# Low parts of six up-weight pairs per PEER layer on GpSimd, and an earlier place for three low parts of the gating unit's output projection

**Trace summary.** How to read it: one execution, slowest core, us unless ns; L and a number is a source line. 1 busy time by engine, 2 the same in 40 slices (tenths; PEclk the granted TensorE clock), 3 DMA queues, 4 the chain that set the end, 5 groups by cost and what they waited for, 6 DMA issues and landing times.

```text
span 2941.2 us, 50075 instructions
## 1 busy us (share of the span) xinstructions
PE 2906.0 (99%) x20826; PEld 2729.2 (93%) x20826; DVE 2238.8 (76%) x3655; ACT 1648.3 (56%) x2521; POOL 260.5 (9%) x233
## 2 busy tenths in 40 slices
PE   9999999999999999999999999999999999999999
PEld 9999999999999999999988888889999998888888
DVE  6887887887788747899766667776769986666676
ACT  5575654566545456556555555556545565555554
POOL 0010001010101001640000000000147000000000
PEclk9999999999999999999999999999999999999999
DMA  7773577775267544557976667655455688666673
GB/s 251 274 261 112 180 271 276 277 271 194 90 251 286 201 172 167 180 180 263 318 249 229 220 224 252 224 193 199 171 187 187 218 305 267 230 233 231 235 244 129
DMA packets 153681, 654.40 MB, mean 222 GB/s; under 512 B 10508, under 2 KB 77648, under 8 KB 78960
## 3 DMA queue, kind: packets, MB, share of 16 engines
q1 hardware_dynamic: 97744, 584.99, 56.8%
q10 hardware_dynamic: 55296, 64.76, 6.5%
q0 software_dynamic: 416, 1.45, 0.2%
HBM read 616.55 MB, written 34.61 MB: 221 GB/s over the span
## 4 chain that ended last, share of the span: by engine, by line
PE 81%; DVE 13%; DMA 3%; ACT 2%; issue 1%; DVEq 0%; ACTq 0%; SPq 0%
PE ps L642 13%; PE ps L632 9%; PE ps L634 9%; PE ps L633 9%; PE ps L637 8%; PE ps L639 8%; PE ps L638 8%; PE ps L643 7%; DVE w_lo L1662 4%; DMA gates<-at 3%; PE ps L842 2%; PE ps L716 1%; PE ps L719 1%; PE ps L717 1%; DVE at L2222 1%; DVE raw L1657 1%
## 5 line engine op out<-in xcount | busy, mean ns | idle before, releaser
L1662 DVE TENSOR_TENSOR w_lo<-raw,w_hi 128x1024 fp32r<-128x1024 f32 x933 | 1140.1, 1231 | 461.6 <-ACT w_hi L1191 460.1
L1191 ACT ACTIVATE w_hi<-raw 128x1024 fp32r<-128x1024 f32 x1000 | 1048.2, 1055 | 540.3 <-PE ps L643 151.4
L632 PE MATMUL ps<-h_hi_lo,w_hi 128*128 128x256 f32 x3248 | 903.3, 278 | 6.6 <-DVE w_lo L1662 5.3
L633 PE MATMUL ps<-h_hi_lo,w_hi 128*128 128x256 f32 x3248 | 894.0, 275 | 0.0
L634 PE MATMUL ps<-h_hi_lo,w_lo 128*128 128x256 f32 x3248 | 893.9, 275 | 0.0
L632 PEld LDWEIGHTS ps<-h_hi_lo,w_hi 128*128 128x128 f32 x3248 | 624.0, 192 | 11.0 <-issue 6.9
L633 PEld LDWEIGHTS ps<-h_hi_lo,w_hi 128*128 128x128 f32 x3248 | 624.3, 192 | 0.3 <-issue 0.2
L634 PEld LDWEIGHTS ps<-h_hi_lo,w_lo 128*128 128x128 f32 x3248 | 624.4, 192 | 0.0
L637 PE MATMUL ps<-w_hi,at 128*128 128x512 f32 x1024 | 388.4, 379 | 1.9 <-DVE at L2240 1.9
L638 PE MATMUL ps<-w_lo,at 128*128 128x512 f32 x1024 | 388.1, 379 | 0.0
L639 PE MATMUL ps<-w_hi,at 128*128 128x512 f32 x1024 | 388.1, 379 | 0.0
(11 more groups left out here) (299 smaller groups left out, 3799.6 us busy)
## 6 DMA issues: line engine op xcount, KB each, us to landing
raw<-in_peer_u SPq DMA_DIRECT2D x128, 1024.0 KB, 5.0
raw<-in_peer_v SPq DMA_DIRECT2D x128, 1024.0 KB, 5.0
raw<-in_ffn_gu SPq DMA_DIRECT2D x87, 1024.0 KB, 4.8
raw<-in_ada_w SPq DMA_DIRECT2D x48, 1024.0 KB, 4.9
raw<-in_ffn_down SPq DMA_DIRECT2D x44, 1024.0 KB, 4.8
gates<-at ACTq DMA_DIRECT2D x32, 1024.0 KB, 6.5
at<-gates ACTq DMA_DIRECT2D x24, 1024.0 KB, 6.2
raw<-in_w_in SPq DMA_DIRECT2D x16, 1024.0 KB, 4.7
```

The source lines that it names most:

```text
L632: e.matmul(o, lhs[0], rhs[0], start=start, stop=False)
L633: e.matmul(o, lhs[0], rhs[1], start=False, stop=False)
L1191: e.activation(whi[:, u % NPAIR, :], raw(k, half), ACT.Copy).then_inc(hi_done.hit(u), 1)
L1662: e.tensor_tensor(wlo[:, m % NPAIR, :], raw(k, half), whi[:, m % NPAIR, :].bitcast(FP), ALU.subtract).then_inc(w_lo_dve.hit(m), 1)
```

**Timings so far.**

| | before |
|---|---|
| time, median of 3 runs | 2946.6 us (2944.89 to 2947.31) |
| the profiled execution's own time | 2943.01 us |
| its span in the profile | 2941.2 us |
| TensorE busy (page, part 1) | 2906.0 us, 99% of the span |
| VectorE busy | 2238.8 us, 76% |
| ScalarE busy | 1648.3 us, 56% |
| GpSimd busy | 260.5 us, 9% |
| TensorE's granted clock, mean | 0.996 |
| chain that ended last: TensorE, VectorE | 81%, 13% |

**Computes.**

```python
def sgu_mixer(h, w_in, b_in, ln_g, ln_b, w_s, b_s, w_out):
    z = jax.nn.gelu(h @ w_in + b_in)
    u, v = jnp.split(z, 2, axis=-1)
    v = layernorm(v, ln_g, ln_b)
    ...
    return (u * s) @ w_out                      # 256 x 3072 @ 3072 x 1024

def peer_ffn(h, w_query, sub_keys, expert_u, expert_v):
    ...                                         # top 16 of 16 x 16 candidates: expert_idx, gates
    u = expert_u[idx]                           # (tokens, 8 * 16, 1024)
    a = jax.nn.gelu(jnp.einsum('tkd,td->tk', u, xb)) * g
    return jnp.einsum('tk,tkd->td', a, expert_v[idx])
```

**Patch.** Of the up-weight pairs 11 to 32, which were all VectorE's, the pairs 18, 20, 22, 24, 26 and 28 become GpSimd's in both PEER layers: 12 units per layer, each by two operations on 128x512. In the gating unit's output VectorE makes the low parts up to unit 8 before it waits for the update of tile 0; before, it made those up to unit 5 there, and unit 6 and the next ones behind that update.

```diff
@@ -147,7 +147,8 @@
         add(("peer_u", l), u, NPOOL - 7, "p", 7)
-        add(("peer_u", l), u, NPAIRS - NPOOL, "v", NPOOL)
+        for i in range(NPOOL, NPAIRS):
+            add(("peer_u", l), u, 1, "p" if NTOP < i < NTOP + NBUILD and (i - NTOP) % 2 else "v", i)
@@ -1701,7 +1702,8 @@
             def out_project(q, key, K, scale, gains=None, c=None):
                 for m in range(KT):
-                    w_lo_upto(unit[key, 0] + ((m + 1) * K - 1) // BLK + NPAIR)
+                    together = max(m, 1) if key == "sgu_out" else m
+                    w_lo_upto(unit[key, 0] + ((together + 1) * K - 1) // BLK + NPAIR)
                     s = scale if isinstance(scale, float) else scale[:, m:m + 1]
                     w.wait_ge(*out_after(c, key, K, m))
```

**Estimate beforehand.** The prediction took VectorE to bound the gate stages, with TensorE nearly full. Two layers at 17.2 us (30.8 - 13.6) lose 34.4 us, less 2.1 us gives +32, rounded to +30: 2977 us, range 2962 to 2990.

**After the run.** Slower: a run takes 0.91% more time than it did.

The changed kernel takes 2973.58 us (median of 4 runs, 2971.89 to 2978.95) where the kernel before, timed beside it, takes 2946.95 us (4 runs, 2944.89 to 2950.24): a ratio of 1.0091 with a 95% interval of [1.0078, 1.0104]. It is 26.6 us slower. The profiled execution took 2972.32 us, its span is 2970.5 us.

What follows compares the result with a forecast made beforehand.

Steps and rivals of the forecast that it cites:

- main step: Gate stages: each GpSimd operation holds up VectorE's back-to-back two-input operations for about its own length, 34.4 us more in both layers.
- VectorE sets the pace in the gate stage, and what it loses the kernel loses: Gate stage: VectorE busy 92.49 of 93.00 us in layer 0; a slower VectorE delays all behind by the whole amount.
- The float16 one-hots wait as the float32 additions do: Gate stage: VectorE's two-input one-hots wait for GpSimd's operation in flight, like the query stage's additions (0.41 to 1.59 us).
- its strongest way to a gain: Gate stage: float16 one-hots run undisturbed, TensorE's 4.1 and 2.1 us idle go: 2940.4 us; chance of faster 0.12.
- What one subtraction of GpSimd costs: Gate stage: each of 24 GpSimd operations per layer costs VectorE about its length, 1.28 us; 30.8 us per layer.
- What VectorE is relieved of: Gate stage: 12 low parts per layer at 1.135 us each leave VectorE, 13.6 us less work.
- The hole in the gating unit's output: Around the first update of x: TensorE idles 2.06 us, of which nearly all should go; counted as 2.1 us gained.
- for the edges: Whole sum: the forecast loss of +32 us was rounded down to +30 us.

**Why the prediction was right in its main step, and where it missed.**

The main cause of the measured 26.6 us is that operations of GpSimd and VectorE's two-input operations shut each other out, in the stage of the gate products, where VectorE sets the pace without a gap. With GpSimd's low parts alone, and the gating unit's output as before, the kernel took 2972.68 us against 2945.94 us; with as many subtractions on GpSimd whose results nobody uses, and all of VectorE's work kept, it took 2996.54 us. In both, one-hots that take 1.22 us in the profile take 2.30 us beside a GpSimd subtraction.

- **VectorE sets the pace in the gate stage, and what it loses the kernel loses: right.** VectorE is busy for 107.49 of 108.00 us of the stage after the change, and TensorE waits there 11.4 us for one-hots. Each stage grew by 13.9 us, 27.9 us in both; with the smaller differences outside the stages, 26.0 us were left at the end of the profiled run once the scatter ahead of the stages is taken off. That 93.92 us became 107.87 us with ten low parts fewer on VectorE shows that the lost time is in waits inside the instructions, which a profile shows as busy time.
- **The float16 one-hots wait as the float32 additions do: right.** The prediction had only additions of 0.41 to 1.59 us in the query stage to go by; its strongest way to a gain, that float16 operations run undisturbed, did not come about. The Trainium skill's page "SBUF — State Buffer" says in its section "Who interferes with whom" that a VectorE instruction with two SBUF inputs contends with a GpSimd instruction that reads SBUF, and in its section "SBUF: two separate sides" that of two such instructions whichever starts first has the shared port pair for the whole instruction while the other is blocked. The traces agree in kind: 2.30 against 1.22 us for VectorE, 2.09 against 1.28 us for GpSimd.
- **What one subtraction of GpSimd costs: the right mechanism, the term too large.** The prediction took its length in the profile, 1.28 us, so 30.8 us per layer for 24 of them. The run whose GpSimd results nobody uses gives 25.3 / 24 = 1.05 us each, 25.3 us per layer. So about 0.2 us of the 1.28 us cost VectorE nothing. By the "whole instruction" of the Trainium skill's page "SBUF — State Buffer", section "SBUF: two separate sides", the price would be the whole 1.28 us, if the profile's length is the instruction's; here the measurement decides.
- **What VectorE is relieved of: the term too large.** The prediction counted 12 low parts, 13.6 us. The chain that ended last leaves VectorE behind the one-hots of the 15th of 16 groups, not, as the prediction had it, the last ones: before the change those of the 16th end 6.9 us later, beside TensorE's work. From the first one-hots to the end of those of the 15th group VectorE makes 11 low parts after and 21 before, 10 fewer, 11.35 us. So 25.3 - 11.35 = 13.95 us in layer 0, where 13.95 us were measured and the prediction had 17.2 us (layer 1: 25.7 - 11.35 = 14.4, measured 13.9 us).
- **The hole in the gating unit's output: mis-sized.** The prediction expected nearly all of TensorE's 2.06 us of idle time around the first update of `x` back. By the stretch that holds it, the earlier low parts gave 0.9 us, and with them alone the time did not differ (ratio 1.0002 [0.9992, 1.0011]). The step that failed is that the low part was all that TensorE waited for. The wait for a low part (1.8 us) turned into one for the update of `x` (0.9 us). The code gives the reason: the third column tile takes the bank of tile 0, as six banks go round and the two joined tiles and four tiles of `z` have taken all six, and the update frees it.
- **Not foreseen: the granted clock of TensorE.** After it had waited 2.29 us for the one-hots of the 15th group, its 32 products took 3.12 us where they had taken 2.01 us, and the stretch behind the stage of layer 0 was 1.5 us longer. The same stretch of layer 1 was 0.5 us shorter all the same, since before the change TensorE waited 1.9 us there for the first gates to come back from memory, after it not at all. Another 1.8 us came back in the last 15 us of the run, most of it where 32 short products took 3.60 us after the change and 4.82 us before it; the granted clock of the 5 us around them was 1.00 and 0.81. What brings the clock down stays open: with GpSimd's low parts alone TensorE waited even longer, 3.88 us, for the one-hots of the 15th group of layer 0, and the 32 products behind that wait took 2.01 us at a granted clock of 1.00.

The sum was +30 us against a measured +26.6 us. That it came so near is in part luck: two terms of the gate stage were each too large, by 5.5 and 2.3 us per layer, and since they have opposite signs, 2.3 us of error cancelled in each layer; and another 2 us went off by rounding down "for the edges", for which the prediction gave no row.

**What to carry to other kernels.**

Before work is moved from VectorE to GpSimd, look at what VectorE does at that moment: beside the searches of the query stage the subtractions kept their 1.28 us, and a search for the maxima of 256 values took 0.41 to 0.43 us every time; beside VectorE's two-input operations each subtraction took 1.05 us from VectorE. GpSimd needs two of them for one low part, and so cost VectorE 2.1 us to save it 1.135 us. Whether one-input operations would be spared in the gate stage as well, no run tested. An instruction that is longer than elsewhere, with another engine's instruction beside it, is a wait that the profile counts as busy time; a second copy of the suspected work whose result nobody uses measures its price without the hand-over. And in front of a wait that is to be removed, look for what would end last in its place.

**What the runs showed of the hardware.**

- The price goes by the length of GpSimd's operation: 1.08 us for 128x512 and 2.18 us for 128x1024 added to VectorE's instruction beside it. Splitting or joining GpSimd's work made no difference that the time shows (2971.86 us in one operation per low part, 2973.58 us in two).
- Neither engine starved the other: with VectorE busy without a gap, GpSimd's operations came in between VectorE's, four of them in 8.37 us, while VectorE's beside them took 2.21 to 2.24 us each.
- TensorE's granted clock was down after a wait of 2.29 us, and at 1.00 again in the stretch behind. Windows of the changed kernel behind the first gate stage (columns as above):

```profile
1435.00:1439.00 4.00, 4.00 (x39) 4.00 (x36) 3.97 (x4) 2.92 (x5) 0.00 (x0) 0.57 0.97 381
1439.00:1443.00 4.00, 4.00 (x38) 4.00 (x37) 3.35 (x4) 1.48 (x2) 0.00 (x0) 1.00 0.29 74
```

A granted clock of 0.57 lies near the lower of the two levels, 1.2 GHz of 2.4, in a stretch where TensorE is busy throughout: a wait can cost more than its own length. It need not. With GpSimd's low parts alone, the products behind a longer wait at the same place ran at full clock (TensorE's timeline, and the window behind it):

```profile
1433.35 2.01 PE L1121 MATMUL ps<-at,at 128*128 128x128 f16 x32 [3.88 <-DVE at L2223]
1433.60:1437.60 4.00, 4.00 (x53) 4.00 (x51) 3.97 (x4) 3.00 (x5) 0.00 (x0) 1.00 0.85 350
```
